# High parts of split weights as steps of ScalarE's own order, and each convolution's SiLU ahead of the next evacuation

**Profiler page.** How to read it: one execution, slowest core, us unless ns; L and a number is a source line. 1 busy time by engine, 2 the same in 40 slices (tenths; PEclk the granted TensorE clock), 3 DMA queues, 4 the chain that set the end, 5 groups by cost and what they waited for, 6 DMA issues and landing times.

```text
span 506.0 us, 6999 instructions; the slowest of 8 cores (503.4 to 506.0 us)
## 1 busy us (share of the span) xinstructions
PE 485.0 (96%) x2560; PEld 304.5 (60%) x2560; DVE 275.4 (54%) x500; ACT 217.2 (43%) x374; POOL 79.4 (16%) x53
## 2 busy tenths in 40 slices
PE   6999999999999999999999999999999999999993
PEld 3585556666766576587764665656868863333341
DVE  2775587458864552985447737585650125633311
ACT  3643465225223723773223235965744432442311
POOL 2041112213211130320301322113000000000000
PEclk9999999999999999999999999999999999999998
DMA  7999678775558665354769995999699979999993
GB/s 185 343 337 294 209 244 244 256 237 170 184 198 281 214 206 194 96 169 126 251 228 287 330 337 165 275 359 335 262 301 344 352 243 304 327 345 338 312 339 120
DMA packets 39730, 130.78 MB, mean 258 GB/s; under 512 B 4305, under 2 KB 8657, under 8 KB 39442
## 3 DMA queue, kind: packets, MB, share of 16 engines
q1 hardware_dynamic: 35008, 125.36, 75.6%
q10 hardware_dynamic: 4690, 4.99, 3.3%
HBM read 130.07 MB, written 0.26 MB: 258 GB/s over the span
## 4 chain that ended last, share of the span: by engine, by line
PE 84%; DMA 7%; DVE 3%; ACT 3%; issue 1%; SPq 1%; DVEq 0%; ACTq 0%
PE bank L616 34%; PE bank L705 33%; DMA raw<-in_stream 7%; PE bank L629 4%; PE bank L713 2%; PE bank L818 2%; PE bank L839 2%; PE bank L873 1%; PE bank L856 1%; PE bank L829 1%; PE bank L832 1%; PE bank L841 1%; PE bank L779 1%; DVE cv L1305 1%; PE bank L683 1%
## 5 line engine op out<-in xcount | busy, mean ns | idle before, releaser
L584 POOL TENSOR_TENSOR w_lo<-raw,w_hi 128x1024 fp32r<-128x1024 f32 x31 | 76.5, 2469 | 270.1 <-ACT w_hi L914 270.1
L616 PE MATMUL bank<-h_hi,w_hi 128*128 128x512 f32 (+1 forms) x264 | 105.3, 399 | 1.4 <-issue 1.4
L616 PE MATMUL bank<-h_lo,w_hi 128*128 128x512 f32 (+1 forms) x264 | 101.5, 384 | 0.0
L616 PE MATMUL bank<-h_hi,w_lo 128*128 128x512 f32 (+1 forms) x264 | 101.5, 384 | 0.0
L982 ACT ACTIVATE btmp<-bank 64x512 f32<-64x512 f32 (+1 forms) x52 | 29.9, 583 | 116.0 <-PE bank L705 115.4
L705 PE MATMUL bank<-raw,own_st 128*64 128x512 f32 (+1 forms) x288 | 73.0, 598 | 1.0 <-DMA raw<-in_stream 1.0
L1305 DVE SCALAR_TENSOR_TENSOR cv<-xpad,cols,cv 128x512 f32<-128x512 f32 x72 | 68.2, 947 | 2.5
L616 PEld LDWEIGHTS bank<-h_hi,w_hi 128*128 128x128 f32 x264 | 49.6, 188 | 27.9 <-issue 17.8
L616 PEld LDWEIGHTS bank<-h_hi,w_lo 128*128 128x128 f32 x264 | 49.6, 188 | 10.1
L616 PEld LDWEIGHTS bank<-h_lo,w_hi 128*128 128x128 f32 x264 | 49.7, 188 | 9.3 <-issue 0.5
L1303 DVE TENSOR_SCALAR cv<-xpad,cols 128x512 f32<-128x512 f32 x24 | 15.3, 638 | 65.2 <-ACT xpad L946 59.9
(11 more groups left out here) (268 smaller groups left out, 564.2 us busy)
## 6 DMA issues: line engine op xcount, KB each, us to landing
raw<-in_stream SPq DMA_DIRECT2D x234, 512.0 KB, 9.8
h_tok<-in_x SPq DMA_DIRECT2D x4, 512.0 KB, 9.6
xt<-in_x ACTq DMA_DIRECT2D x4, 512.0 KB, 8.9
memT<-in_memT ACTq DMA_DIRECT2D x1, 1024.0 KB, 9.7
mem<-in_mem ACTq DMA_DIRECT2D x1, 1024.0 KB, 8.4
q_tok<-in_x_own ACTq DMA_DIRECT2D x1, 256.0 KB, 8.8
zg<-in_post ACTq DMA_DIRECT2D x1, 256.0 KB, 10.4
zg<-in_fpost ACTq DMA_DIRECT2D x1, 256.0 KB, 8.7
```

The source lines that it names most:

```text
L584: g.tensor_tensor(w_lo[SLOT[n]][:], raw[SLOT[n]][:], w_hi[ORDER[n] % HI_RING][:].bitcast(F32), ALU.subtract).then_inc(sem("lo_pool"), 1)
L616: last = mm(bank[use % 2][:, c], l[:, w], rr[:, k, c], start=k == 0 and j == 0, stop=k == KT - 1 and j == 2)
```

**Old kernel.**

- Time, median of 3 runs: 510.34 us (509.74 to 510.84)
- The profiled execution: 508.06 us, span of its slowest core 506.0 us
- Spans of the 8 cores: 503.4 to 506.0 us
- Granted TensorE clock, mean of each core: 0.995 to 0.998 of full
- TensorE matmul busy: 485.0 us (96% of the span)
- VectorE, ScalarE, GpSimd busy: 275.4, 217.2, 79.4 us
- Chain that ended last: PE 84%, DMA 7%, DVE 3%, ACT 3%

**Reference program.**

```
h = rmsnorm(x, norm_mix_pre)
proj = h @ w_in                      # columns: hq hf hi hog | z xBC dt | xq | gates
conv = conv_general_dilated(xbc, conv_w, causal, 4 taps, depthwise)
xbc = silu(conv + conv_b)
xs, bm, cm = split(xbc)              # 2048 | 1024 | 1024 channels
...                                  # chunked scan over xs, bm, cm with decays from dt
```

**Change tried.** High parts become steps of their own in STEPS: ("hi", kind, c) makes the high part of one tile, and stands ahead of the tile before it, from ("hi", "S", 3) to ("hi", "f", 1); the ones for f 2 to f 7 stand at places between other steps. The first three are made at the end of the norm step. The rule and its constant are gone. Second, ScalarE's part of ("A", "S", s) does the SiLU of tile s - 1 before it evacuates tile s, where it did so after it. The other engines' instructions and their order are the same. The diff, with the list cut to some of its rows:

```diff
@@ STEPS @@
 STEPS = [("norm",), ("B", "C", 0), ("lb",), ("memTload",),
-    ("A", "S", 0), ("A", "S", 1), ("dt",), ("dtT",), ("A", "S", 2), ("dtg",), ("B", "C", 1), ("dtd",),
-    ("A", "S", 3), ("T", "C", 0), ("B", "z", 0), ("dtc",), ("segin",), ("cconv",), ("A", "S", 4), ("dtL",), ("cact",), ("B", "z", 1),
-    ("A", "S", 5), ("sT", 0), ("B", "xq", 0), ("zsilu", 0), ("zsilu", 1),
-    ("A", "S", 6), ("sY", 0), ("B", "xq", 1),
...
-    ("A", "S", 20), ("sY", 5), ("B", "wv", 1), ("T", "ssm", 0),
-    ("A", "S", 21), ("xload", 0), ("xload", 1), ("T", "xa", 0), ("sT", 6), ("B", "brxa", 0),
...
-    ("A", "S", 23), ("csilu", 23), ("B", "brssm", 1), ("merge", "brssm", 1),
-    ("A", "f", 0), ("sT", 7), ("B", "q", 0),
...
-    ("A", "f", 3), ("hgA", 1), ("hgL", 1), ("ssmn", 1), ("hgB", 1), ("hgE", 1), ("own", 1), ("hgC", 1), ("hgS", 0), ("B", "gate", 1), ("xhi", 1),
...
+    ("A", "S", 0), ("A", "S", 1), ("dt",), ("dtT",), ("hi", "S", 3), ("A", "S", 2), ("dtg",), ("B", "C", 1), ("dtd",),
+    ("hi", "S", 4), ("A", "S", 3), ("T", "C", 0), ("B", "z", 0), ("dtc",), ("segin",), ("cconv",), ("hi", "S", 5), ("A", "S", 4), ("dtL",), ("cact",), ("B", "z", 1),
+    ("hi", "S", 6), ("A", "S", 5), ("sT", 0), ("B", "xq", 0), ("zsilu", 0), ("zsilu", 1),
+    ("hi", "S", 7), ("A", "S", 6), ("sY", 0), ("B", "xq", 1),
...
+    ("hi", "S", 21), ("A", "S", 20), ("sY", 5), ("B", "wv", 1), ("T", "ssm", 0),
+    ("hi", "S", 22), ("A", "S", 21), ("xload", 0), ("xload", 1), ("T", "xa", 0), ("sT", 6), ("B", "brxa", 0),
...
+    ("hi", "f", 0), ("A", "S", 23), ("csilu", 23), ("B", "brssm", 1), ("merge", "brssm", 1),
+    ("hi", "f", 1), ("A", "f", 0), ("sT", 7), ("B", "q", 0), ("hi", "f", 2),
...
+    ("A", "f", 3), ("hgA", 1), ("hgL", 1), ("hi", "f", 5), ("ssmn", 1), ("hgB", 1), ("hgE", 1), ("own", 1), ("hgC", 1), ("hgS", 0), ("B", "gate", 1), ("xhi", 1),
...
@@ -196,7 +196,6 @@
             _uses[_b] += 1
 
 HI_RING, RAW_RING = 3, 13
-AHEAD = 6
 
 
 def slabs_before(step):
@@ -899,19 +898,14 @@
         def _(act):
             f = nc.scalar.activation
             ch = Chain(act, "act_chain")
-            made = [0]
-
-            def hi_parts(upto, after):
-
-                while made[0] < min(upto + 1, NSLABS) and HI_BEFORE.get(made[0], -1) <= after:
-                    n = made[0]
-                    made[0] += 1
-                    if DIRECT[n]:
-                        continue
-                    act.wait_ge(sem(f"raw_in{SLOT[n]}"), 16 * (SLOT_USE[n] + 1))
-                    if n in HI_BEFORE:
-                        act.wait_ge(sem("slab_used"), HI_BEFORE[n] + 1)
-                    f(w_hi[ORDER[n] % HI_RING][:], raw[SLOT[n]][:], ACT.Copy).then_inc(sem("hi_ready"), 1)
+
+            def high_weights(kind, c):
+
+                n = FIRST_SLAB[kind, c]
+                act.wait_ge(sem(f"raw_in{SLOT[n]}"), 16 * (SLOT_USE[n] + 1))
+                if n in HI_BEFORE:
+                    act.wait_ge(sem("slab_used"), HI_BEFORE[n] + 1)
+                f(w_hi[ORDER[n] % HI_RING][:], raw[SLOT[n]][:], ACT.Copy).then_inc(sem("hi_ready"), 1)
 
             tables = [None]
 
@@ -934,7 +928,8 @@
 
             def all_tokens(kind, s):
                 n, use = FIRST_SLAB[kind, s], A_USE[kind, s]
-                hi_parts(n + 1, n - 1)
+                if kind == "S" and s and ("csilu", s - 1) not in STEPS:
+                    conv_silu(s - 1)
                 b = bank[use % 2]
                 act.wait_ge(sem("slab_used"), n + 1)
                 if kind == "f":
@@ -945,9 +940,6 @@
                     wait(act, "conv", s - 1)
                     ins = f(xpad[s % 2][:, 0:T], b[:], ACT.Copy)
                 ins.then_inc(sem("a_evac"), 1)
-                hi_parts(n + AHEAD, n)
-                if kind == "S" and s and ("csilu", s - 1) not in STEPS:
-                    conv_silu(s - 1)
 
             def conv_silu(j):
                 act.wait_ge(sem("conv"), j + 1)
@@ -983,13 +975,11 @@
 
             def own_tokens(kind, c):
                 n = LAST_SLAB[kind, c]
-                hi_parts(n + 1, FIRST_SLAB[kind, c] - 1)
                 if kind == "C":
                     u = UNIT["C", c]
                     wait(act, "b_evac", u - 1)
                     act.wait_ge(sem("slab_used"), n + 1)
                     f(c_tok[:, 512 * c:512 * c + 512], bank[2 + u % 2][0:OWH, :], ACT.Copy).then_inc(sem("b_tmp"), 1)
-                    hi_parts(n + AHEAD, n)
                     return
                 if kind == "down":
                     if c in DOWN_ENDS:
@@ -1034,9 +1023,10 @@
                     rstd(x_rs[:, t:t + 1], x_ss[:, t:t + 1], D).then_inc(sem("x_rs"), 1)
                     if t:
                         high_part(t - 1)
-                hi_parts(FIRST_SLAB["S", 0], -1)
+                high_weights("S", 0)
                 high_part(TT - 1)
-                hi_parts(FIRST_SLAB["S", 0] + 2, -1)
+                high_weights("S", 1)
+                high_weights("S", 2)
 
             def high_part(t):
                 act.wait_ge(sem("x_T"), t + 1)
@@ -1257,7 +1247,7 @@
                 down_squares(2)
                 row_rstd(2)
 
-            do = {"uxe": up_residual,
+            do = {"hi": high_weights, "uxe": up_residual,
                   "A": all_tokens, "B": own_tokens, "T": token_to_channel, "norm": norm, "lb": lower_bound, "dtg": dt_log,
                   "ogsilu": og_silu, "hgL": hg_log, "hgE": hg_exp, "dt": dt_softplus, "dtc": dt_decays,
                   "dtL": own_decays, "own": own_exps, "hgS": hg_scores, "xhi": token_scale, "xload": token_load, "memTload": memory_load, "X": scores_by_tokens,
```

More of the change, by code:

```diff
@@ L71 @@
 STEPS = [("norm",), ("B", "C", 0), ("lb",), ("memTload",),
[13 rows of a table removed]
-    ("A", "S", 16), ("sT", 4), ("gsig", 4), ("gsig", 5), ("gsig", 2), ("pnorm",),
[5 rows of a table removed]
-    ("A", "S", 22), ("xload", 2), ("xload", 3), ("sY", 6), ("merge", "brxa", 0), ("B", "brxa", 1), ("merge", "brxa", 1), ("B", "brssm", 0), ("merge", "brssm", 0),
-    ("A", "S", 23), ("csilu", 23), ("B", "brssm", 1), ("merge", "brssm", 1),
-    ("A", "f", 0), ("sT", 7), ("B", "q", 0),
-    ("A", "f", 1), ("sY", 7), ("hgA", 0), ("hgL", 0), ("B", "q", 1), ("hgB", 0), ("xhi", 0), ("qsilu",), ("hgE", 0), ("own", 0), ("hgC", 0),
-    ("A", "f", 2), ("T", "q", 0), ("ownload",), ("own2", 0), ("B", "gate", 0), ("ssmq", 1),
-    ("A", "f", 3), ("hgA", 1), ("hgL", 1), ("ssmn", 1), ("hgB", 1), ("hgE", 1), ("own", 1), ("hgC", 1), ("hgS", 0), ("B", "gate", 1), ("xhi", 1),
[19 rows of a table added]
+    ("hi", "S", 23), ("A", "S", 22), ("xload", 2), ("xload", 3), ("sY", 6), ("merge", "brxa", 0), ("B", "brxa", 1), ("merge", "brxa", 1), ("B", "brssm", 0), ("merge", "brssm", 0),
+    ("hi", "f", 0), ("A", "S", 23), ("csilu", 23), ("B", "brssm", 1), ("merge", "brssm", 1),
+    ("hi", "f", 1), ("A", "f", 0), ("sT", 7), ("B", "q", 0), ("hi", "f", 2),
+    ("A", "f", 1), ("sY", 7), ("hgA", 0), ("hgL", 0), ("B", "q", 1), ("hi", "f", 3), ("hgB", 0), ("xhi", 0), ("qsilu",), ("hgE", 0), ("own", 0), ("hgC", 0),
+    ("A", "f", 2), ("T", "q", 0), ("ownload",), ("own2", 0), ("B", "gate", 0), ("hi", "f", 4), ("ssmq", 1),
+    ("A", "f", 3), ("hgA", 1), ("hgL", 1), ("hi", "f", 5), ("ssmn", 1), ("hgB", 1), ("hgE", 1), ("own", 1), ("hgC", 1), ("hgS", 0), ("B", "gate", 1), ("xhi", 1),
     ("gsig", 0), ("gsig", 1),
-    ("A", "f", 4), ("T", "ssm", 1), ("own2", 1), ("B", "og", 0),
-    ("A", "f", 5), ("hgA", 2), ("hgL", 2), ("hgB", 2), ("hgE", 2), ("own", 2), ("hgC", 2), ("hgS", 1), ("B", "brssm", 2), ("merge", "brssm", 2), ("xhi", 2), ("xhi", 3),
+    ("A", "f", 4), ("T", "ssm", 1), ("own2", 1), ("B", "og", 0), ("hi", "f", 6),
+    ("A", "f", 5), ("hi", "f", 7), ("hgA", 2), ("hgL", 2), ("hgB", 2), ("hgE", 2), ("own", 2), ("hgC", 2), ("hgS", 1), ("B", "brssm", 2), ("merge", "brssm", 2), ("xhi", 2), ("xhi", 3),
     ("A", "f", 6), ("own2", 2),
```

**Estimate beforehand.** TensorE was taken to set the time, at 84% of the span. Minus 0.8 us for the SiLU, minus 0.1 for knock-ons and plus 0.1 for tile S 1 gave minus 0.8 us: 509.5 us, range 508.4 to 511.3.

**Outcome.** The edit saved 0.8% of the run time.

The kernel takes 506.35 us (505.95, 506.33 and 506.37 in three executions) where it took 510.34: faster by 0.8%, at a ratio of 0.992 with a 95% interval of 0.9897 to 0.9942. Forecast were 509.5 us and a range from 508.4, so the change is worth some five times what was given to it. In the two profiled executions the span of the slowest core fell from 506.0 to 504.2 us, and the time from 508.06 to 506.33 us.

What follows compares the result with a forecast made beforehand.

Steps and rivals of the forecast that it cites:

- the two short waits of TensorE: Between 20 and 320 us, TensorE's only waits for the ScalarE lines touched; the change can win no more than these.
- most high parts: For most tiles the old rule already made the next tile's high part just behind the evacuation of the step before.
- one late one in the weight loads: A late high part met once, in 0.8 us of weight loads, which run ahead of the matmuls; given nothing.
- The SiLU ahead of the evacuation: At the transposes of sT 6, tile 20's SiLU fits into ScalarE's idle time before the evacuation: minus 0.8 us.
- everything unnamed: Small knock-ons anywhere in the kernel that the prediction could not name: minus 0.1 us.
- The delay of tile S 1's evacuation: It must wait for the first convolution, a table load and a SiLU, ending near 39.0 us: about plus 0.1 us.
- The slower case: First 80 us: ScalarE's queue, held by convolutions and unlanded weights, delays evacuations and dt work 1.5 to 2 us; chance 0.16.

**Why the prediction was wrong.**

The direction was right, and so was one wait of 0.84 us; the size was not. The prediction held that the change can win no more than the two short waits of TensorE that the profile puts to ScalarE, and forecast 0.8 us. That step failed: three other gains were given nothing or nearly nothing. What the change took from TensorE, at each place and on all cores alike, sums to 3.3 us up to the last projection:

- **Late low parts, 1.56 us, the largest share.** The prediction read from the steps that most high parts (the copies of raw weights that ScalarE makes) stay where they were, found one late one in the weight loads (0.8 us) and gave it nothing. That one was not late: the weight loads stand idle for the same 0.81 us ahead of 18 split tiles before the change and of 20 after it, and the tile at 125.4 us, the one where the profile names ScalarE, had its high part 11 us earlier. By the traces eleven of 32 start 1.3 to 12.4 us later than before and two start 12.8 and 11.0 us earlier. These two had held TensorE: GpSimd's low part of tile S 23 ended at 277.16 us and the tile began at 277.27, behind 0.87 us of idle TensorE, and tile f 5 stood so at 340.87 behind 0.55 us. The tiles start 0.94 and 0.62 us earlier for it. With these two high parts alone put back the kernel stood 1.46 us behind at the last projection. What the reading missed: these waits are in the list of TensorE's waits, as 1.4 us that "issue" ended, and the prediction looked only at the lines that named ScalarE.
- **VectorE no longer held by GpSimd ahead of the products of sY 4 (the outputs of the scan's group 4), 1.15 us, of which 0.65 was lost again at once.** The prediction took ScalarE and its queue as the only link between a high part and TensorE. The other is GpSimd: its subtraction follows each high part by 0.1 us, and a VectorE operation that begins beside it and reads two operands from SBUF ends only 0.28 or 0.55 us behind it, by its kind and size. In the kernel before this took one convolution operation of tile 16 from 0.75 to 2.78 us, and TensorE waited 1.1 us. With that one high part alone moved back the convolution took 4.35 in place of 2.33 us and TensorE waited 1.2 us again. What was lost again is the same effect at the operations on prob (the attention's probabilities), 2.64 for 0.88 us, and a wait of 0.6.
- **The SiLU ahead of the evacuation, 0.84 us at sT 6, as forecast (0.8).** Alone, this part brought 0.91 us up to the last projection. On top of the moved high parts it brought only 0.2, since it also brought the high part of tile S 18 0.9 us forward, and with it GpSimd, just in time to hold prob.
- **Two waits of the first 135 us, 0.51 us together, where 0.1 was allowed for everything unnamed.** They ended in "DVE L" and "ACT CBT" before (0.2 and 0.7 us), and the kernel with only the high parts moved has this gain whole. In the traces the first came from the high part of S 5, made just ahead of a copy (wd) that the matrix L needs, and from GpSimd's subtraction beside the product with wd (0.78 us in place of 0.29). The second came from a high part and a SiLU in a row ahead of the copy of CBT; the SiLU moved alone brought its 0.24 us as well. No run moved these instructions one by one.
- **The delay of tile S 1's evacuation, forecast at 0.1 us, cost nothing here.** The prediction added up ScalarE's queue rightly, but the copy behind it (dtT) waits for TensorE in both kernels. The delay did cost up to 0.7 us with the SiLU moved alone, where the high part of S 3 still stands between that evacuation and the copy; the change moves it behind the copy.

The slower case, at 512.0 us, did not come: the wait of ScalarE's high parts for weights not landed fell from 1.7 to 0.5 us.

The main cause of the measured gain is thus the place of the high parts, which alone brought 3.1 of the 3.3 us, by two waits for low parts and one chain through GpSimd and VectorE. Over whole executions it holds too. As a mean over all cores at a clock over 0.99, the span was 505.97 us before (50 cores), 503.12 with only the high parts moved (28), 505.19 with only the SiLU moved (38) and 502.61 after (28, at another time): 2.9, 0.8 and 3.4 us. The single times of the two parts, 508.65 and 508.5 us in one execution each, do not tell them apart.

The times fell by 4.0 us, with an interval of 3.0 to 5.3 (0.9897 and 0.9942 of 510.34), in which these 3.4 us lie. The two profiled executions alone would say 2.2 us at the last matmul. But the one of the kernel before was a fast one (508.06 us, where three others took 509.74 to 510.84), and in that of the kernel after TensorE waited up to 2.0 us for weights near its end. What stays open is why these waits for weights near the end differ from core to core and from execution to execution (0.7 to 2.9 us of the gain were left at the last matmul).

On the port, the Trainium skill (SBUF — State Buffer, "Who interferes with whom") states that a VectorE instruction with two inputs in SBUF contends with a GpSimd instruction that reads SBUF, and that the second to issue is fully blocked, not slowed in proportion. The trace agrees for the convolution (xpad and cv, 2.72 to 2.83 us in place of 0.75, each ending 0.55 us behind GpSimd) and for prob and yg. The hold is not quite full in it: 0.55 us behind GpSimd's end is less than the 0.75 us that the operation takes alone. By the same page of the Trainium skill a tensor_scalar can contend too, in a two-port mode; here it was held as well, 1.91 us for 0.55, ending 0.28 us behind GpSimd, and no run shows which mode it ran in.

**What to carry to other kernels.**

A wait that the profile puts to "issue" in front of an instruction with several inputs is to be checked against each input's end: a gap that closes 0.1 us behind another engine's last write may well be a wait for it, and putting that write earlier or later tells. Here moving the two writes took the waits away, and moving them back brought them back. Before moving work of an engine off the critical path, ask what it triggers on a third engine and what that then runs beside; with twelve high parts moved to meet the convolution, the same 2.4 us of GpSimd cost nothing at seven places in a row (12.6 us more on VectorE, none on TensorE) and 1.6 us at a place where TensorE stood right behind VectorE; at another such place one moved high part cost 1.2 us. Where two parts of a change move the same queue, their gains need not add (0.9 and 3.1 made 3.3).

**What was not expected of the hardware.**

- A VectorE operation held by GpSimd ends at a fixed distance behind GpSimd's, however early beside it it had begun: 0.55 us for scalar_tensor_tensor on 128x512 (0.75 alone; begun 0.12 or 0.38 us into GpSimd's, and in eleven cases with twelve high parts moved to meet it 546 to 554 ns on the four cores read), 0.28 us for tensor_scalar on 128x512 (0.55 alone; begun 0.5 to 1.6 us into GpSimd's), 1.08 us for a tensor_tensor_scan (1.20 alone, 3.33 held, at one place in each kernel).
- GpSimd pays less than VectorE: its subtraction takes 2.35 to 2.40 us as a rule, 2.56 to 2.61 where it began while a convolution operation ran, 3.3 beside the scan, and 3.87 at most.
- Between the kernels before and after, each of TensorE's steps up to 472 us repeats within about 0.1 us on all eight cores, so differences of 0.25 us can be read from single traces where spans scatter by 1 us and more.
